# Turned list tiles, and transposes without a reader in the last three expert passes of a one-core decoder step

### What is the reference?

```python
D_MODEL, N_EXPERTS, TOP_K, D_EXPERT = 1024, 64, 8, 256

def moe(h, ...):                       # h: tokens x 1024
    scores = sigmoid(h @ w_router)     # tokens x 64
    ...                                # eidx: the 8 chosen experts of a token, w: their weights
    gates = einsum('tk,tke->te', w, one_hot(eidx))
    hg = einsum('td,edf->tef', h, w_gate_e)
    hu = einsum('td,edf->tef', h, w_up_e)
    act = silu(hg) * hu * gates[..., None]
    routed = einsum('tef,efd->td', act, w_down_e)
    return routed + (silu(h @ w_gate_sh) * (h @ w_up_sh)) @ w_down_sh

x = x + moe(rmsnorm(x, norm2))         # 520 tokens: 512 of the prompt, 8 samples
y = rmsnorm(x, final_norm)
```

### What was edited?

Each tile of a list is now loaded in two parts, turned by k lanes: lane c0 + k gets the tile's first row, and the tile's last k rows go to its first k lanes, c0 to c0 + k - 1. k is 11 times the running number of the tile, modulo 16. The table that says which row a lane holds is built to match. The number of the expert is read once for neighbouring tiles of the same expert. In the passes 39, 40 and 41 TensorE makes twelve transposes of the identity into a bank that nothing reads, ahead of `pe_up`.

```diff
+def turned(u):
+    parts = []
+    for n, (r, c0, width, first) in enumerate(UNITS[u]):
+        k = 11 * (TILES_BEFORE[u] + n) % 16
+        parts.append((r, c0 + k, width - k, first))
+        if k:
+            parts.append((r, c0, k, first + width - k))
+    return parts
+
+TILES_BEFORE = [sum(len(t) for t in UNITS[:u]) for u in range(NU)]
...
 def lists_landed(u):
-    return 16 * sum(len(UNITS[w]) for w in range(u % LISTS, u + 1, LISTS))
+    return 16 * sum(len(turned(w)) for w in range(u % LISTS, u + 1, LISTS))
...
-            for r, c0, width, first in UNITS[u]:
-                e = act.value_load(order_i[0:1, r:r + 1], min_val=0, max_val=NE - 1)
+            e, known = None, None
+            for r, c0, width, first in turned(u):
+                if r != known:
+                    e, known = act.value_load(order_i[0:1, r:r + 1], min_val=0, max_val=NE - 1), r
                 act.dma_start(lists[u % META][c0:c0 + width, :],
...
+        def stay_busy(n):
+            for _ in range(n):
+                nc.tensor.transpose(bank[7][:, 0:P], ident[:], ident[:])
...
             for u in range(NU):
+                if u >= NU - 3:
+                    stay_busy(12)
                 pe_up(pe, u)
...
     for u, tiles in enumerate(UNITS):
+        for r_, c0, width, first in turned(u):
+            unit[c0:c0 + width, u] = first + np.arange(width)
         for r_, c0, width, first in tiles:
-            unit[c0:c0 + width, u] = first + np.arange(width)
```

### What does the profiler show before the change?

One profiled execution on the slowest core, in us unless ns is written; L12 is line 12 of the kernel. 1 busy time (PEld: TensorE's weight loads), 2 busy tenths in 40 slices (PEclk: granted clock), 3 DMA queues, 4 the chain that ended last, 5 costly groups with the idle time before them and its releaser, 6 DMA issues.

```text
span 1097.5 us, 13692 instructions
## 1 busy us (share of the span) xinstructions
PE 934.3 (85%) x4773; PEld 440.3 (40%) x4773; DVE 404.1 (37%) x975; ACT 202.2 (18%) x415; POOL 242.0 (22%) x301
## 2 busy tenths in 40 slices
PE   4979987997988889799899897899797979999784
PEld 3564555465534544333333332333232324333231
DVE  5957447857873652123111111111111111111116
ACT  6050031141213131111111110111110111111103
POOL 1910029002300166102111211112111210222012
PEclk9989998998999899899899998999898999999988
DMA  9720120231226118899999999999999999999945
GB/s 325 304 77 5 74 78 0 77 90 70 47 79 231 46 55 346 359 377 385 394 381 384 385 389 392 376 381 374 370 394 382 372 374 376 359 339 388 381 147 195
DMA packets 66421, 289.66 MB, mean 264 GB/s; under 512 B 17291, under 2 KB 18539, under 8 KB 41392
## 3 DMA queue, kind: packets, MB, share of 16 engines
q1 hardware_dynamic: 45376, 250.21, 57.7%
q0 software_dynamic: 13232, 35.04, 12.2%
q10 hardware_dynamic: 7744, 3.53, 1.2%
HBM read 257.14 MB, written 41.18 MB: 272 GB/s over the span
## 4 chain that ended last, share of the span: by engine, by line
PE 47%; issue 29%; DVE 13%; ACT 5%; DMA 4%; ACTq 1%; SPq 0%; POOL 0%; DVEq 0%; POOLq 0%
PE bank L998 24%; PE bank L1944 21%; DVE arena L1592 3%; DVE arena L698 2%; PE bank L1036 2%; DMA prm<-expert_lists 1%; DVE arena L800 1%; ACT arena L1265 1%; DMA sum_rows<-arena,xs 1%; ACT arena L1252 1%; DVE bb L720 1%; DMA qkv_samples<-arena 1%; DVE arena L1923 1%; DMA arena<-in_x_prompt 1%; DVE arena L1905 1%
## 5 line engine op out<-in xcount | busy, mean ns | idle before, releaser
L998 PE MATMUL bank<-arena 128*32 128x512 f32 (+6 forms) x2930 | 539.7, 601 | 82.2 <-issue 52.9
L998 PEld LDWEIGHTS bank<-arena 128*32 128x32 f32 (+3 forms) x2930 | 198.3, 132 | 391.1 <-issue 376.4
L1944 PE MATMUL bank<-arena 128*128 128x512 f32 (+9 forms) x1208 | 309.2, 444 | 32.7 <-ACT arena L1549 8.5
L1944 PEld LDWEIGHTS bank<-arena 128*128 128x128 f32 (+4 forms) x1208 | 173.0, 191 | 162.3 <-issue 128.8
L465 POOL DMA_INDIRECT arena<-h_rows,xs x42 | 43.6, 1039 | 466.7 <-DVE bb L720 455.3
L698 DVE SCALAR_TENSOR_TENSOR arena<-arena,xs,bank 128x256 f32<-128x256 f32 x42 | 27.7, 660 | 312.1 <-issue 271.5
L695 DVE COPY arena<-bank 128x512 f32<-128x512 f32 x41 | 28.4, 692 | 179.1 <-PE bank L998 174.6
L554 ACT ACTIVATE arena<-bank 128x256 f32<-128x256 f32 x42 | 16.1, 383 | 328.7 <-PE bank L998 284.2
L474 POOL DMA_INDIRECT sum_rows<-arena,xs x41 | 64.6, 1576 | 53.4 <-DVE arena L695 30.6
L1592 DVE TENSOR_TENSOR arena<-arena 64x512 f32<-64x512 f32 (+8 forms) x79 | 68.3, 865 | 6.5 <-DMA arena<-o_samples 3.8
L484 POOL DMA_INDIRECT expert_lists<-arena,ncim x40 | 39.8, 994 | 91.4 <-issue 87.7
(11 more groups left out here) (231 smaller groups left out, 529.1 us busy)
## 6 DMA issues: line engine op xcount, KB each, us to landing
arena<-in_w_gate_e SPq DMA_DIRECT2D x64, 1024.0 KB, 18.4
arena<-in_w_up_e SPq DMA_DIRECT2D x64, 1024.0 KB, 34.5
arena<-in_w_down_e SPq DMA_DIRECT2D x64, 1024.0 KB, 33.8
arena<-in_w_in SPq DMA_DIRECT2D x5, 2048.0 KB, 9.0
expert_lists<-arena SPq DMA_DIRECT2D x1, 8482.5 KB, 28.9
arena<-in_x_prompt SPq DMA_DIRECT2D x8, 512.0 KB, 5.9
arena<-in_w_out SPq DMA_DIRECT2D x2, 2048.0 KB, 8.3
arena<-sum_rows SPq DMA_DIRECT2D x8, 512.0 KB, 7.9
```

The costliest lines, as they stand in the source:

```text
L998: return nc.tensor.matmul(o, l, r, start=start, stop=stop, skip_group_check=True)
L1944: return nc.tensor.matmul(o, l, r, start=start, stop=stop, skip_group_check=True, **kw)
```

### How long did it take before?

| | before |
|---|---|
| median of 3 runs | 1099.96 us (1099.4 to 1100.63) |
| profiled execution: its time, its span | 1099.3 us, 1097.5 us |
| PE busy | 934.3 us, 85% of the span |
| DVE, ACT, POOL busy | 404.1, 202.2, 242.0 us |
| DMA: packets, MB, mean GB/s | 66421, 289.66, 264 |
| DMA share and GB/s, 560 to 640 us | 1.03, 382 |
| DMA share and GB/s, 800 to 880 us | 1.02, 381 |
| granted clock of TensorE, 1053 to 1059 us | 1.00 |
| granted clock of TensorE, 1059 to 1061 us | 1.00 |
| granted clock of TensorE, 1061 to 1065 us | 0.57 |

### What did the forecast say?

It took the arrival of expert weights, delayed by lagging DMA engines, to bound the end. Taking 9 us of a 13 us gain, with nearly free transposes and a possible clock gain of 1.5 us less 0.5 us, it predicted 1090.0 us, 1083 to 1098.

### Faster or slower?

New time over old: 1.0515, so slower.

The change made the kernel slower: 1155.82 us (median of 4 runs, 1154.36 to 1158.32) against 1099.68 us beside it. The ratio is 1.0515, with a 95% interval of 1.0492 to 1.0537.

What follows compares the result with a forecast made beforehand.

Steps and rivals of the forecast that it cites:

- ScalarE's more numerous list issues: ScalarE's queue in the expert passes: issuing more list loads, 3.40 us for four, fits before its next work at 938.28 us.
- the place of the empty lanes: List tiles fill from their first lane; with fixed engines per lane, empty end lanes give some engines about 90 extra packets.
- The trickle: Expert weights before the last gate and up projections: 52 to 108 GB/s until 1060 us; some 1.6 MB, 4 us at 385 GB/s.
- a lag of a few DMA engines: End of the expert weights: one or a few DMA engines lag some 15 us while the others are done.
- The forecast for a turn without cost: Last weights, evenly spread, arrive at about 1048 us, 13 us earlier; 9 us of it taken, as the turn is imperfect.
- nearly nothing for the transposes: Twelve transposes on TensorE cost 1.6 us and lie in idle times of 2.57 and 1.99 us, so nearly free.
- The gain of 1.5 us by the clock: Last pass's projections: transposes may keep TensorE's clock up, about 7.3 us instead of 8.78 us; 0.5 us lost in final sums.
- The way to a slower kernel: Skipped rows dealt to engines regardless of lanes: lag stays, small transfers and transposes remain, about 1103 us; chance of slower 0.09.

### Why was the prediction wrong?

Forecast was 1090 us, faster; measured were 1155.82 us, slower, a ratio of 1.0515.

- **The step that failed: that ScalarE's more numerous list issues (3.40 us for four) fit before its next work.** It priced the issue of the loads and took for granted that a part lands as fast as a whole tile. The issue did fit in many passes (4.62 us for eight), though not at the start of the stage, where thirteen took 18.61 us instead of 7.61 us for seven, and TensorE lost 11 us. The landing was the larger loss: eight parts issued from 581.32 us on were complete 28.5 us later, where a load had taken 4.7 to 7.1 us, and a list has one pass of 13 us to land in.
- **The main cause of the slowdown is the row counts of the parts, many of which have no large divisor.** With these parts alone, no lane turned, the kernel took 1168.27 us (one run); with parts of 16, 48 and 112 rows, and even more of them, it took 1104.74 us. The wait of VectorE for lists was 197.8 us in the one and 9.1 us in the other (189.0 us in the changed kernel, 6.9 us before). It reached TensorE by way of the gating, the step between its two multiplications, which stands behind the list in VectorE's order: 85.3 us of waiting instead of 10.8.
- **What a row count does.** A part of 29 rows instead of 28, and 61 instead of 60, made 1289.19 us out of 1110.99 us. It is not that these counts are odd: in the changed kernel parts of 122 and 6 rows landed 26.5 us after the issue, parts of 121 and 7 rows within 12.7 us. The page "DMA: Bandwidth & Descriptors" of the Trainium skill, section "Why a DMA increments its semaphore by 16 and not by 1", says that a DMA uses the largest number of engines up to 16 that divides the slowest dimension of both sides, and, from the queues of ScalarE and SyncE, the lowest-numbered ones. Both steps agree, and so does the end of the stall, where the list got one packet in 0.26 us while a packet of weights took 0.28 us; which engines they were, the trace doesn't show. An estimate by that page for that stall: parts of 24, 8, 29, 3, 18, 14, 23 and 9 rows put 60 rows on the first engine. The list of the pass before was complete at 586.60 us, 5.3 us after the issue; 60 rows, each behind a packet of weights of 0.28 us, take 17 us more. That gives 22 us, and 28.5 us were measured; the rest stays open.
- **That the place of the empty lanes delays the last weights was right.** The prediction read the trickle of 52 to 108 GB/s ahead of the last projections as a lag of a few DMA engines, which the empty lanes at each tile's end leave with more rows than the others. The trickle comes, at least in good part, from that place; that it is a few engines is still argued, since no row shows a single engine. With every other tile turned by 16 lanes, loaded in even parts, the kernel took 1090.01 us (ratio 0.9913, 0.9882 to 0.9944), and the last projections started at 1048.58 instead of 1061.03 us, where the prediction had the weights at about 1048 us. The forecast for a turn without cost, 9 us and nearly nothing for the transposes, held, though for another turn than the one it was made for. The trickle was to move 1.6 MB; its slices add up to 1.8 MB (1439 GB/s times 1.25 us), which makes 4.7 us instead of 4 and changes little. In the changed kernel the gain could not show, as the lists held the passes back; the weights came early (TensorE's wait ahead of the projections fell from 50.3 to 12.6 us). So how well its own turn, by 11 times the number of the tile, spreads the rows was not measured.
- **The transposes** are nearly free, as forecast: with them alone 1100.01 us, ratio 1.0004 (0.9984 to 1.0025). The gain of 1.5 us by the clock did not come in that run: 2.20 us of idleness lay behind the transposes of the last pass, and its projections took 8.74 us, against 8.78 us before. With every other tile turned it did come: 7.09 us.
- **The way to a slower kernel** that was named, skipped rows dealt out regardless of lanes, 1103 us, did not happen. The one that did was not among the rivals.

### What carries over to other kernels?

When a load is cut in two, count more than bytes and issues: look at how the row counts of the parts divide. Parts of 28 and 60 rows and parts of 29 and 61 rows were 178 us apart here; parts of 16, 48 and 112 rows cost 5 us. A small load that an in-order engine waits for ahead of urgent work has a deadline; find how long it has (here one pass, 13 us) and compare the landing with it, not the issue. Where DMA engines run full for long, empty lanes at fixed places can leave a few of them behind, which shows as a low, long rate at the end of the stage.

### What did the runs show of the hardware that was not expected?

- ScalarE can stand in the issue of a DMA: the longest took 0.74 us before, 6.29 us after, and 13.93 us with parts of 3 rows. The activations behind it wait. What it stands for, no row shows.
- The lists of a pass are 33 KB (128 rows of 260 bytes) among 6 MB of weights, and only by how their rows were cut they slowed the kernel by 5%.
- Beside full DMA engines a list of poorly divisible parts got 19 packets in 5 us; with no weights moving, in the kernel with parts of 3 rows, 55 in 0.8 us.
- After 2.20 us without matmuls, behind twelve transposes, the projections took 8.74 us (granted clock 0.59 from 1061 to 1065 us); after 1.27 us in the same run, and after 1.63 us with every other tile turned, they took 7.09 us. But with even parts they took 7.09 us after 2.27 us of idleness as well, so the length of the idle time alone doesn't tell.
